# Delta rule inverses through whole zeroed matrices in DRAM, outputs added ahead of the inverse, and identity products in TensorE's waits

## The edit

- In DRAM, M and the two inverses of each direction get whole 128x128 matrices per head (`whole_m`, `whole_inverse`, `whole_turned`; a head's matrices are 129 x 128 numbers apart, so that all 64 diagonal blocks of 8 heads lie at one constant stride). M goes out whole, in one transfer for each half of the heads as soon as that half is ready (2 transfers instead of 8); the diagonal blocks are read from it by one transfer with pieces of 64 bytes.
- The two inverse matrices in DRAM are zeroed once, in the stage before (`zeros_sp`, from 128 columns of the constants that are now zero), and the inverse blocks are written onto their diagonals; two transfers (instead of 16) bring each direction's whole matrices to SBUF. The clearing of `DTd` on GpSimd and of `DMd` on ScalarE goes away.
- On GpSimd, the addition of step n-1's output (`added`) comes ahead of the inverse of step n+2.
- `awake` adds products of the identity matrix to the TensorE stream: in the opening norm, after the squares' sums of three mixers or feed-forward layers, in the norms between layers (`Post`), at the gates, at the start of the latent attention, at the start of the delta rule (18 and 60, where 40 stood) and its end (12 and 20), and in the first items of the last attention.

The diff, with the unchanged lines around cut:

```diff
@@ -18,6 +18,7 @@
 GROUP = 8
+HEAD = 129 * 128
 BUSY = {("y", 4): lambda n: 0, ("d", 4): lambda n: 0 if 1 <= n < 10 else 3 if n < 11 else 5,
@@ -133,7 +134,7 @@
         lv.append((i // 2 == j // 2) & (i == j + 1))
-    c["lvF"] = np.concatenate(lv, 1)
+    c["lvF"] = np.concatenate([0.0 * lv[0]] + lv[1:], 1)
     c["lvB"] = np.concatenate([m.T for m in lv], 1)
@@ -817,6 +818,8 @@
                     e.mm(banks[7], ones, SQ[f % 2], f == 0, f == 7).then_inc(*P.up(("square_sum", f)))
+                for _ in range(20):
+                    e.mm(banks[6][:, 0:128], ones, ones)
                 for half in range(2):
@@ -997,12 +1000,18 @@
+        def awake(e, count, at):
+
+            for _ in range(count):
+                e.mm(at, ident, ident)
+
         def square_sums_pe(e, P, st, acc, last):
...
             e.mm(banks[7], ones, last, False, True).then_inc(*P.up(("rms_sum",)))
+            awake(e, 18, banks[0][:, 0:128])
@@ -1834,11 +1843,13 @@
                 if self.more:
+                    awake(e, 14, banks[6][:, 256:384])
                     for lo, n, xs, w in self.todo:
...
                                 *P.up(("next_sum", w)))
+                    awake(e, 14, banks[0][:, 0:128])
@@ -1937,11 +1948,13 @@
                         gate_sums_pe(e)
+                awake(e, 6, banks[6][:, 0:128])
                 for i, src in enumerate((PG, PB)):
...
                     e.tr(banks[7][0:96, 192 + 128 * i:320 + 128 * i], src, ident).then_inc(*P.up(("rows_T", i)))
+                awake(e, 9, banks[6][:, 0:128])
@@ -2221,6 +2234,7 @@
                 t, landed = W.tile("kvv", 0, 0, 4)
+                awake(e, 14, banks[6][:, 0:128])
                 e.wait_ge(*landed)
@@ -2344,12 +2358,12 @@
             assert pos[0] <= kept
-            blocks = nc.dram_tensor("diagonal_blocks", [2, 8, 8, 16, 16], F32, kind="Internal").ap()
-            inverses, turned_inverses = (nc.dram_tensor(x, [2, 8, 8, 16, 16], F32, kind="Internal").ap()
-                                         for x in ("inverse_blocks", "turned_inverse_blocks"))
-            decay_in, beta_in, blocks_out, blocks_in, inverse_out, inverse_in = (
+            whole_m, whole_inverse, whole_turned = (nc.dram_tensor(x, [2, 8 * HEAD], F32, kind="Internal").ap()
+                                                    for x in ("whole_m", "whole_inverse", "whole_turned"))
+            decay_in, beta_in, m_out, blocks_in, inverse_out, inverse_in = (
                 [sem(f"{x}{d}") for d in range(2)] for x in
-                ("decay_in", "beta_in", "blocks_out", "blocks_in", "inverse_out", "inverse_in"))
+                ("decay_in", "beta_in", "m_out", "blocks_in", "inverse_out", "inverse_in"))
+            zeros_out = sem("zeros_out")
             hg = small(1)
@@ -2394,7 +2408,7 @@
                     use(n, "o")
-            use("out", 3), use("out", 0)
+            use("out", 3), use("end"), use("out", 0)
             complete = {5: 2, 4: 3, 2: 8, 1: 9, 3: 10, 0: 11}
@@ -2420,10 +2434,23 @@
+            def rows_of(whole, d, h0=0, heads=8):
+                return bass.AP(whole.tensor, (8 * d + h0) * HEAD, [[128, 128], [HEAD, heads], [1, 128]])
+
+            def blocks_of(whole, d):
+                return bass.AP(whole.tensor, 8 * d * HEAD, [[HEAD // 8, 64], [128, 16], [1, 16]])
+
+            def zeros_sp(e):
+
+                for whole in (whole_inverse, whole_turned):
+                    for d in range(2):
+                        e.load(rows_of(whole, d), d_const[:, 0:128].unsqueeze(1).broadcast_to([128, 8, 128])).then_inc(zeros_out, 16)
+
             def front_sp(e):
...
                 e.wait_ge(*mst.at("q_turn", 7))
+                zeros_sp(e)
                 e.wait_ge(*mst.at("panel", late - 1))
@@ -2462,25 +2489,29 @@
                 d = n % 2
-                e.wait_ge(*st.at("mt", n, 1))
-                for b in range(8):
-                    e.load(blocks[d, :, b].rearrange("m r c -> r m c"), g3(mt_of(n))[col(b, 16), :, col(b, 16)]).then_inc(blocks_out[d], 16)
-                e.wait_ge(blocks_out[d], 128 * (n // 2 + 1))
+                for y in range(2):
+                    e.wait_ge(*st.at("mt", n, y))
+                    e.load(rows_of(whole_m, d, 4 * y, 4), g3(mt_of(n))[:, 4 * y:4 * y + 4, :]).then_inc(m_out[d], 16)
+                e.wait_ge(m_out[d], 32 * (n // 2 + 1))
                 if n >= 2:
                     e.wait_ge(*st.at("inverse", n - 2))
-                e.load(BLK[d], blocks[d].rearrange("m b r c -> (m b) (r c)")).then_inc(blocks_in[d], 16)
+                e.load(BLK[d].rearrange("p (r c) -> p r c", c=16), blocks_of(whole_m, d)).then_inc(blocks_in[d], 16)
...
                 e.wait_ge(*st.at("inverse", n))
-                for dst, src in ((inverses, INV), (turned_inverses, INVT)):
-                    e.load(dst[d].rearrange("m b r c -> (m b) (r c)"), src[d]).then_inc(inverse_out[d], 16)
+                e.wait_ge(zeros_out, 64)
+                if n >= 2:
+                    e.wait_ge(inverse_in[d], 32 * (n // 2))
+                for whole, src in ((whole_inverse, INV), (whole_turned, INVT)):
+                    e.load(blocks_of(whole, d), src[d].rearrange("p (r c) -> p r c", c=16)).then_inc(inverse_out[d], 16)
                 e.wait_ge(inverse_out[d], 32 * (n // 2 + 1))
-                e.wait_ge(*st.at("cleared", n))
-                e.wait_ge(*st.at("d_cleared", n))
-                for b in range(8):
-                    for dst, src in ((DMd, turned_inverses), (DTd, inverses)):
-                        e.load(g3(dst[d])[col(b, 16), :, col(b, 16)], src[d, :, b].rearrange("m r c -> r m c")).then_inc(inverse_in[d], 16)
+                if n >= 2:
+                    e.wait_ge(*st.at("u_sum", n - 2))
+                else:
+                    e.wait_ge(*mst.at("score", 47))
+                for dst, whole in ((DMd, whole_turned), (DTd, whole_inverse)):
+                    e.load(g3(dst[d]), rows_of(whole, d)).then_inc(inverse_in[d], 16)
@@ -2554,16 +2585,16 @@
                 kq(0), tokens(0, 0), tokens(0, 1)
+                free(e, 0, "y", 0, 4)
+                awake(e, 18, bank(0, "y", 0, 4)[:, 0:128])
                 kk(2)
-                free(e, 0, "y", 0, 4)
-                for _ in range(40):
-                    e.mm(bank(0, "y", 0, 4)[:, 0:128], ident, ident)
+                awake(e, 60, bank(0, "y", 0, 4)[:, 0:128])
                 for n in range(12):
...
                         out(5)
-                    e.wait_ge(inverse_in[d], 256 * (n // 2 + 1))
+                    e.wait_ge(inverse_in[d], 32 * (n // 2 + 1))
                     r, q = par(1 - d), par(d)
@@ -2646,7 +2677,11 @@
                         out_of(n)
-                out(3), out(0)
+                out(3)
+                free(e, "end")
+                awake(e, 12, bank("end")[:, 0:128])
+                out(0)
+                awake(e, 20, bank("end")[:, 0:128])
@@ -2682,12 +2717,6 @@
                 after(e, st)
-                def d_cleared(n):
-                    if n < 12:
-                        for y in range(2):
-                            e.act(DM[2 * (n % 2) + y], K["lvF"][:, 0:512], ACT.Copy, scale=0.0).then_inc(*A.up(("d_cleared", n)))
-
-                d_cleared(0), d_cleared(1)
                 decay(2)
@@ -2711,7 +2740,6 @@
                     e.act(U[d], bank(n, "u"), ACT.Copy).then_inc(*A.up(("u", n), ("read", n, "u")))
-                    d_cleared(n + 2)
                     if n == 10:
@@ -2901,16 +2929,6 @@
-            def cleared_pool(e, n):
-
-                if n < 12:
-                    if n >= 2:
-                        e.wait_ge(*st.at("u_sum", n - 2))
-                    if n == 0:
-                        e.wait_ge(*mst.at("score", 47))
-                    e.wait_ge(*G.now())
-                    e.memset(DTd[n % 2], 0.0).then_inc(*G.up(("cleared", n)))
-
             def inverse_pool(e, n):
@@ -2937,7 +2955,6 @@
                 if i == 53:
-                    cleared_pool(e, 0)
                     inverse_pool(e, 0)
@@ -2956,17 +2973,14 @@
-                cleared_pool(e, 1)
                 inverse(1)
...
                     d = n % 2
-                    if n:
-                        cleared_pool(e, n + 1)
-                    inverse(n + 2)
                     if 1 <= n < 10:
                         added(n - 1)
+                    inverse(n + 2)
                     if 1 <= n < 11:
@@ -3411,7 +3425,13 @@
                 after(e, st)
-                att.pe(e)
+
+                def first_items(i, u):
+                    if i in (2, 3):
+                        awake(e, 18 if i == 2 else 4, att.tbanks[1][:, 0:128])
+                    return u
+
+                att.pe(e, first_items)
...
                 after(e, st)
```

## The computation

```python
def delta_rule_chunked(q, k, v, g, beta, s0):
    ...
    gc = jnp.cumsum(gch, -1)
    ...
    decay = jnp.exp(jnp.where(tril, gc[..., :, None] - gc[..., None, :], -jnp.inf))
    kb = kc * bc[..., None]
    vb = vc * bc[..., None]
    m = jnp.where(strict, jnp.einsum('bhncd,bhnsd->bhncs', kb, kc) * decay, 0.0)
    eye = jnp.eye(cl, dtype=f32)
    tmat = lax.linalg.triangular_solve(m + eye, jnp.broadcast_to(eye, m.shape), left_side=True,
                                       lower=True, unit_diagonal=True)
    u = jnp.einsum('bhncs,bhnsv->bhncv', tmat, vb)
    w = jnp.einsum('bhncs,bhnsk->bhnck', tmat, kb * jnp.exp(gc)[..., None])
    qk = jnp.einsum('bhncd,bhnsd->bhncs', qc, kc) * decay
    ...
    def step(s, inp):
        u_i, w_i, qk_i, qd_i, kd_i, gl_i = inp
        v_new = u_i - jnp.einsum('bhck,bhkv->bhcv', w_i, s)
        o_i = jnp.einsum('bhck,bhkv->bhcv', qd_i, s) + jnp.einsum('bhcs,bhsv->bhcv', qk_i, v_new)
        s = s * gl_i[..., None, None] + jnp.einsum('bhck,bhcv->bhkv', kd_i, v_new)
        return s, o_i
    ...
```

## Baseline

| what | value |
|---|---|
| median of 3 executions | 3486.26 us (3484.14 to 3488.44) |
| the profiled execution, time / span | 3480.27 us / 3481.9 us |
| mean granted TensorE clock | 0.971 |
| busy: PE, DVE, ACT, POOL | 3246.3, 1723.8, 1279.6, 1175.9 us |
| steps 1 to 8 of the delta rule (1768 to 1960 us): PE busy | 180.9 of 192 us |
| granted clock, 1960 to 1984 us / 1984 to 2008 us / 2008 to 2040 us | 0.72 / 0.86 / 0.79 |
| granted clock, 1864 to 1888 us; the other 24 us stretches from 1768 to 1960 us | 0.86; 1.00 |
| DMA share of 16 engines, 1768 to 1960 us | 0.14 to 0.25 |

### Its profile

How to read it: one execution, slowest core, us unless ns; L and a number is a source line. 1 busy time by engine, 2 the same in 40 slices (tenths; PEclk the granted TensorE clock), 3 DMA queues, 4 the chain that set the end, 5 groups by cost and what they waited for, 6 DMA issues and landing times.

```text
span 3481.9 us, 44614 instructions
## 1 busy us (share of the span) xinstructions
PE 3246.3 (93%) x18228; PEld 2547.3 (73%) x18228; DVE 1723.8 (50%) x3140; ACT 1279.6 (37%) x2274; POOL 1175.9 (34%) x962
## 2 busy tenths in 40 slices
PE   7999999987899998989899988999999998999998
PEld 3346888655688876755688877888887777868886
DVE  6754446588476677624566544122223318741223
ACT  2413223347432236625523234211213436743222
POOL 0133444542144442221265323222222342044443
PEclk9999999999999998999999899999999999999999
DMA  7513555310155542100122121111111111012221
GB/s 301 195 73 151 205 205 206 135 49 1 73 205 205 205 181 105 49 26 1 43 57 53 41 85 49 49 73 49 73 67 55 55 49 68 1 73 97 97 97 73
DMA packets 82413, 337.23 MB, mean 97 GB/s; under 512 B 46433, under 2 KB 50209, under 8 KB 57377
## 3 DMA queue, kind: packets, MB, share of 16 engines
q1 hardware_dynamic: 81344, 332.14, 25.7%
q10 hardware_dynamic: 864, 2.24, 0.2%
HBM read 326.64 MB, written 7.70 MB: 96 GB/s over the span
## 4 chain that ended last, share of the span: by engine, by line
PE 72%; DVE 14%; ACT 5%; POOL 3%; DMA 2%; issue 2%; SPq 1%; POOLq 0%; DVEq 0%; ACTq 0%
PE PSB L681 17%; PE PSB L685 17%; PE PSB L682 17%; PE PSB L1279 2%; PE PSB L1301 2%; PE PSB L1288 2%; PE PSB L563 2%; DVE SB L2073 2%; DVE SB L396 1%; DVE SB L1373 1%; DMA SB<-in_ada 1%; PE PSB L707 1%; PE PSB L708 1%; PE PSB L710 1%; DVE SB L1389 1%
## 5 line engine op out<-in xcount | busy, mean ns | idle before, releaser
L685 PE MATMUL PSB<-R,WSR 128*128 128x512 f32 (+1 forms) x3084 | 1013.9, 366 | 0.0
L621 POOL TENSOR_TENSOR WSR<-SB,ahead 128x1024 fp32r<-128x1024 f32 x182 | 436.1, 2397 | 757.3 <-ACT ahead L598 720.4
L681 PE MATMUL PSB<-R,ahead 128*128 128x512 f32 (+1 forms) x1664 | 612.6, 368 | 3.0 <-POOL WSR L621 3.0
L682 PE MATMUL PSB<-R,ahead 128*128 128x512 f32 (+1 forms) x1664 | 592.6, 366 | 0.0
L685 PEld LDWEIGHTS PSB<-R,WSR 128*128 128x128 f32 x3084 | 531.9, 189 | 65.0
L681 PEld LDWEIGHTS PSB<-R,ahead 128*128 128x128 f32 x1664 | 312.7, 188 | 74.9 <-POOL WSR L621 4.1
L682 PEld LDWEIGHTS PSB<-R,ahead 128*128 128x128 f32 x1664 | 312.7, 188 | 52.6 <-issue 0.7
L621 POOL TENSOR_TENSOR WSR<-SB,ffn_weights 128x1024 fp32r<-128x1024 f32 x96 | 229.9, 2395 | 333.5 <-ACT ffn_weights L598 333.5
L681 PE MATMUL PSB<-R,ffn_weights 128*128 128x512 f32 x868 | 323.8, 373 | 0.9 <-POOL WSR L621 0.9
L682 PE MATMUL PSB<-R,ffn_weights 128*128 128x512 f32 x868 | 316.6, 372 | 0.0
L598 ACT ACTIVATE ahead<-SB 128x1024 fp32r<-128x1024 f32 x164 | 172.8, 1055 | 349.6 <-PE PSB L685 261.9
(11 more groups left out here) (446 smaller groups left out, 5759.1 us busy)
## 6 DMA issues: line engine op xcount, KB each, us to landing
SB<-in_w SPq DMA_DIRECT2D x95, 2048.0 KB, 7.6
SB<-in_ada SPq DMA_DIRECT2D x96, 1024.0 KB, 4.9
SB<-gate_rows SPq DMA_DIRECT2D x12, 512.0 KB, 4.0
SB<-in_rpb SPq DMA_DIRECT2D x8, 448.0 KB, 4.2
spill<-SB SPq DMA_DIRECT2D x1, 3072.0 KB, 9.6
SB<-gate_rows SPq DMA_DIRECT2D x24, 128.0 KB, 3.9
SB<-spill SPq DMA_DIRECT2D x1, 3072.0 KB, 10.0
SB<-in_x SPq DMA_DIRECT2D x8, 256.0 KB, 6.5
```

Source lines behind the costliest of these rows:

```text
L621: e.tt(lr, t, hf, ALU.subtract).then_inc(*G.up(("lo", self.e0 + j)))
L681: e.mm(b[:, 0:n], wh, xh[:, lo:lo + n], x == 0, False)
L682: e.mm(b[:, 0:n], wh, xl[:, lo:lo + n], False, False)
L685: ins = e.mm(b[:, 0:n], wl, xh[:, lo:lo + n], False, last)
```

## Expected

The prediction took TensorE to bound the kernel nearly everywhere, with a chain of waits over GpSimd in the delta rule. Its terms, 9 + 3 + 4 + 1 + 5 + 17 = 39 us, gave 3447 us, range 3424 to 3472.

## On the chip

Faster: a run takes 1.0% less time than it did.

| | before | after |
|---|---|---|
| median | 3485.28 us (4 executions) | 3448.84 us (3446.87 to 3454.75, 4 executions) |
| ratio after / before | | 0.9896, 95% interval 0.9882 to 0.9910 |
| span of the profiled execution | 3481.9 us | 3445.1 us |
| mean granted clock | 0.971 | 0.987 |

The kernel became 36.4 us (1.0%) faster. From the mean clock, an estimate: TensorE was granted half speed for 2 x (1 - 0.971) x 3481.9 = 202 us before and for 2 x (1 - 0.987) x 3445.1 = 90 us after.

The account below looks back on a forecast made before the run.

Parts of the forecast that it names:

- the cause named first: Delta rule steps: adding the previous output ahead of the inverse on GpSimd opens the loop of waits; 9 us of idle time.
- Steps of the delta rule: Delta rule: 9 us of TensorE's idle time in steps 1 to 8, 3 us clock dip, 5 us in steps 9 to 11.
- one clock dip: Delta rule, inside steps 1 to 8: the one dip of the clock goes, counted at 3 us.
- the one for steps 9 to 11: Delta rule, steps 9 to 11: without the last waits for GpSimd the clock stays up, about 5 us.
- TensorE's own order takes 21.3 us a step: Delta rule: with the loop over DRAM and GpSimd open, TensorE's own order of about 21.3 us sets a step.
- The start of the delta rule: First inverse sooner with 2 issues for 16, about 4 of 7.7 us; M leaving by two transfers, about 1 us.
- The new identity products: Delta rule's end, waits on L1029, norms between layers, gates: about ten places at 1.7 us each, 17 us.
- The 3 us of low clock: Behind a 6 us wait, the first fourteen or so large matmuls came 0.43 us apart instead of 0.23, losing 3 us.
- The risk: Delta rule: 64-byte pieces land late, TensorE waits 5 us for the inverse in each of twelve steps, about 3529 us; slower 0.04.

## Review

### Why the prediction came out right in sum, and which terms were mis-sized

The main cause of the gain is the order on GpSimd. With nothing changed but the addition of the previous output moved ahead of the inverse, the kernel fell from 3486.90 to 3462.61 us, 24.3 of the 36.4 us. In the kernel before, VectorE's product of the carried state could not overwrite its tile until GpSimd had added it to the output, and GpSimd did that only behind an inverse of about 11 us that itself waited for M over DRAM; VectorE waited 14.9 us for the sum over 6 steps, TensorE 8.6 us behind it. With the addition first, VectorE does not wait for it at all. From step 0 to the last product of step 11 the kernel before took 269.1 us, with this one edit 247.9 us, and with the whole change 247.7 us: the order alone gives all that the delta rule's steps gained.

- **Forecast: about 39 us, 3447 us in all. Measured: 36.4 us, 3448.84 us.** The direction and the cause named first held. That the total came within 2 us is in part luck: by the two traces (36.8 us in all) the delta rule's steps gave 4.4 us more than forecast, and its start and the identity products outside it together 6.6 us less.
- **Steps of the delta rule, forecast 17 us (9 of idle time, 3 for one clock dip, 5 for the low clock in the last steps). Measured: 21.4 us from step 0 to the last product of step 11 in the traces.** Steps 1 to 8 fell from 175.6 to 162.5 us, 13.2 us where 12 were forecast. The term that was too small is the one for steps 9 to 11: step 9 fell from 27.4 to 22.5 us and the two behind it from 44.2 to 41.7 us, 7.4 us where 5 were forecast. In step 9 the granted clock rose from 0.86 to 1.00, and a wait of 1.6 us for VectorE behind GpSimd's sum went too; in the last two it rose only from 0.86 to 0.92, so the clock did not stay up throughout. Another 0.8 us came in step 0, for which nothing was counted.
- **A step of the reasoning failed without harm to the sum: that TensorE's own order takes 21.3 us a step.** Eight such steps would have been only 5.2 us shorter than the 175.6 us before, so it did not fit the 12 us counted from idle time and clock. It was read from steps of the old trace that seemed undisturbed and still held the wait: VectorE's carried product began 0.11 us behind the end of GpSimd's sum in the first of them, and TensorE waited 0.75 us for it. Undisturbed, a step takes 20.3 us.
- **The start of the delta rule, forecast 5 us (4 for the inverses' way in, 1 for M's way out). Measured: 3.2 us between the changed kernel and the one before, and 3.9 us for the whole matrices alone** (34.2 us from the first product of M to step 0 with the small transfers, 30.3 us with the whole ones, identity products as before in both). The inverses came in 3.1 us sooner and M was out 2.1 us sooner, but 1.3 us went to the blocks' two trips in pieces of 64 bytes, which the sum had at nothing. TensorE's wait for the first inverse fell from 7.6 to 4.3 us by them. Whole matrices without new identity products took the kernel with the addition moved from 3462.61 to 3458.38 us, 4.2 us, so their gain lies nearly all here; the steps are 20.3 us either way.
- **The new identity products, forecast 17 us at ten places of 1.7 us. Measured: 9.5 us; without them the changed kernel took 3458.38 us.** Each of the two kernels against its own executions of the kernel before, it is 7.9 us; with the products alone added to the kernel before it is 12.6 us; and in the traces of the whole change 12.2 us lie outside the delta rule (7.7 ahead of it, 4.5 behind). Every one of these is below 17. This is the term that was most mis-sized. Per place the estimate was near: removing those in the norms alone costs 10.1 us, and the trace of the kernel before has seven waits of up to 5 us there, so about 1.4 us each. The count was too high. The 3 us of low clock read at the end of the delta rule are not to be had: without the products at its two ends the kernel took 3447.12 us, no more than with them. At the start the wait is ended by the inverse's transfer, and at the end VectorE makes the next eight operands over 13 us, so products at full clock only wait for them. The other places (gates, opening norm, attentions) were not removed by themselves; what the norms' places leave for them does not show in the medians.
- **The risk, that whole matrices in small pieces land too late, did not come.** From 1757 to 1949 us the DMA engines' share was 0.47, where it had been 0.14 to 0.25 (transfers grew by about 1.4 MB a step by the tiles' sizes, where 1.5 was forecast), and TensorE waited for an inverse only at the start. The blocks are made two and three steps ahead, and SyncE issues 10 transfers a step for M, the blocks, the inverses and the decays where 30 stood, which leaves room for the longer landings.
- **The parts overlap.** With the addition ahead and without the new identity products the whole matrices are worth 4.2 us; with the products and the addition behind the inverse they are worth 14.3 us (3474.28 against 3460.02 us), and VectorE's wait for the sum falls from 13.6 to 3.6 us. A likely reason is that M reaches GpSimd sooner, which shortens the very wait that the order removes. The order is worth 24.3 us alone and 11.2 us beside everything else.

What the clock was worth: between the changed kernel with and without its identity products the time at half speed differs by 90 us (mean granted clock 0.987 and 0.974) and the kernel by 9.5 us. The Trainium skill, TensorE: Matmul & The Clock Gate, section "HAM oscillation — how this bites in real kernels", reckons the cost of throttled time as half of it; by that rule 90 us would be an estimate of 45 us. The measurement decides: here half clock cost time where TensorE set the pace, as in the norms' first products (0.43 us apart instead of 0.23), and cost nothing at the end of the delta rule, where VectorE did. How the rest of the 90 us divides was not measured place by place.

### What to carry to other kernels

When an in-order engine has a short piece of work that another engine's buffer depends on and a long one that is needed only steps later, put the short one first, and look for the wait through the chain (buffer, then reader, then accumulator bank) and not in the busy shares. A step time read as "undisturbed" is a floor only if no engine in it waits for one outside; ask what each wait inside it ended on, and set the step time against the idle time that is to go: the two must give the same sum. Products that hold the clock up pay where TensorE itself sets the pace right behind the wait, and they cost nothing where they end before the operand comes (5.99 us from the last real product to the next one in the second mixer's opening norm, with and without them).

### What the runs showed of the hardware

- Transfers of 64 KB in 1,024 pieces of 64 bytes took 2.6 to 2.7 us from issue to landing, against 2.1 to 2.2 us in pieces of 1 KB; 512 KB from DRAM in 1,024 pieces of 512 bytes took 4.1 us, and 5.5 us for the second of two issued together. One transfer on SyncE's queue mostly took 0.36 to 0.68 us to issue for 1,024 pieces, 0.43 us for 128 and 0.45 to 0.60 us for 64, so the number of transfers cost far more than the number of pieces. The landing times after (KB each, median us):

```profile
whole_m<-SB SPq DMA_DIRECT2D x24, 256.0 KB, 3.4
SB<-whole_turned SPq DMA_DIRECT2D x12, 512.0 KB, 4.1
SB<-whole_inverse SPq DMA_DIRECT2D x12, 512.0 KB, 5.5
...
SB<-whole_m SPq DMA_DIRECT2D x12, 64.0 KB, 2.7
whole_inverse<-SB SPq DMA_DIRECT2D x12, 64.0 KB, 2.6
```

The same before, in pieces of 1 KB:

```profile
SB<-diagonal_blocks SPq DMA_DIRECT2D x12, 64.0 KB, 2.2
inverse_blocks<-SB SPq DMA_DIRECT2D x12, 64.0 KB, 2.1
```

- The Trainium skill, DMA: Bandwidth & Descriptors, section "Specifications", puts the least size for full rate at 512 bytes, with a read-modify-write below it. The trace agrees in kind: with the same 64 KB, the pieces of 64 bytes landed half a microsecond later than those of 1 KB; what caused the difference, no run here shows.
- An identity product of 128x128 took 0.23 us at full clock (18 of them 4.18 us, two entries each), and the eight products that end a step of the delta rule (L2673, two entries each) took 1.93 us at full and 3.62 us at half clock, a factor of 1.9.
